# A decoder block with sparse attention on one core: 96 rows in place of 64 in two kinds of score products

## What was changed

The first product of the compressed scores and the window maxima's product over the keys take rows 0 to 95 of both operands in place of 0 to 63. Their stationary operand is `qa_w` in place of `qb`, whose rows 0 to 63 hold the same numbers. Rows 64 to 95 of the keys are zeros: those of `ka_w` were already, those of `keys_a` are set by one more clear of 64 partitions on GpSimd. The sums are the same.

```diff
--- before.py
+++ after.py
@@ -522,6 +522,7 @@
             for t in (consts.qa_w, consts.qa_s):
                 link(nc.gpsimd.memset(t[64:, :, :, :].bitcast(F32), 0.0))
             link(nc.gpsimd.memset(consts.ka_w[64:, :, :].bitcast(F32), 0.0))
+            link(nc.gpsimd.memset(keys_a[64:, :, :].bitcast(F32), 0.0))
             for t in (consts.ka_w, consts.ka_s):
                 link(nc.gpsimd.memset(t[MAX_ROW:MAX_ROW + 1, :, :].bitcast(F32), 1.0))
 
@@ -1329,7 +1330,7 @@
                                      start=True, stop=False, skip_group_check=True)
                     for h in range(HPG):
                         out = front_ps[:, h * P:(h + 1) * P]
-                        nc.tensor.matmul(out, qb[0:HEAD, qr, g * HPG + h, :], cmp_a[0:HEAD, g, :],
+                        nc.tensor.matmul(out, qa_w[0:MAX_ROW, qr, g * HPG + h, :], cmp_a[0:MAX_ROW, g, :],
                                          start=False, stop=False, skip_group_check=True)
                         mm = nc.tensor.matmul(out, qb[:, qr, g * HPG + h, :], cmp_b[:, g, :],
                                               start=False, stop=h == HPG - 1, skip_group_check=True)
@@ -1345,8 +1346,8 @@
                         slots = sorted(j % WR for j in plan.key_tiles(u, WIN))
                         runs = [(at, slot) for at, slot in enumerate(slots) if slot - 1 not in slots]
                         for (first, slot), (end, _) in zip(runs, runs[1:] + [(len(slots), None)]):
-                            mm = nc.tensor.matmul(bank[:, first * P:end * P], qb[0:HEAD, qr, g * HPG + h, :],
-                                                  ka_w[0:HEAD, g, slot * P:(slot + end - first) * P],
+                            mm = nc.tensor.matmul(bank[:, first * P:end * P], qa_w[0:MAX_ROW, qr, g * HPG + h, :],
+                                                  ka_w[0:MAX_ROW, g, slot * P:(slot + end - first) * P],
                                                   start=first == 0, stop=False, skip_group_check=True)
                         for mask, j in ((beyond, i - 2), (causal, i)):
                             if j >= 0:
```

## The program it belongs to

```python
h = rms_norm(x, norm_mix); z = h @ w_in          # 2048 x 1024, one layer
y_ret, y_conv = retention(...), short_conv(...)
# sparse attention, 8 heads of 64, 2 groups of keys and values
k_cmp = rms_norm(compress(k_c, pe_k, w1_k, w2_k), k_gain)     # 127 compressed keys
p_cmp = masked_softmax(einsum('bghsd,bngd->bghsn', qh, k_cmp), cmp_mask)
o_cmp = einsum('bghsn,bngd->bghsd', p_cmp, v_cmp)
# top 8 of 32 blocks of 64 keys by p_cmp -> selected attention o_slc
# window of 256 keys:
p_win = masked_softmax(einsum('bghiqd,bgikd->bghiqk', q_win, kw_band), win_mask)
o = gates[0] * o_cmp + gates[1] * o_slc + gates[2] * o_win
x = x + concat(y_ret, y_conv, o) @ w_out
x = x + square(relu(rms_norm(x) @ w_up)) @ w_down
```

## Where the time went without the edit

| | |
|---|---|
| median of 3 runs | 3548.8 us (3538.61 to 3555.4) |
| span of the profiled execution | 3548.2 us |
| TensorE busy | 3275.4 us (92%) |
| weight loads busy | 2548.7 us (72%) |
| VectorE busy | 1518.4 us (43%) |
| ScalarE busy | 998.4 us (28%) |
| GpSimd busy | 1080.3 us (30%) |
| mean granted TensorE clock | 0.941 of 2.4 GHz |

### Its profile

How to read it: one execution, slowest core, us unless ns; L and a number is a source line. 1 busy time by engine, 2 the same in 40 slices (tenths; PEclk the granted TensorE clock), 3 DMA queues, 4 the chain that set the end, 5 groups by cost and what they waited for, 6 DMA issues and landing times. The chain is left out here.

```text
span 3548.2 us, 42759 instructions
## 1 busy us (share of the span) xinstructions
PE 3275.4 (92%) x15308; PEld 2548.7 (72%) x15308; DVE 1518.4 (43%) x2824; ACT 998.4 (28%) x1652; POOL 1080.3 (30%) x615
## 2 busy tenths in 40 slices
PE   7999997578889889999998969999999999999999
PEld 7999997555545445555546848888788888888887
DVE  3113111145665676666543224335433543353333
ACT  3012000023333444444431012223222322232221
POOL 3222122142332322222001024444444444444442
PEclk9999998557788999999999979999999999999999
DMA  4223223110110100010004333222332242323321
GB/s 170 96 94 114 96 78 91 51 51 32 46 48 32 63 32 32 32 63 7 7 7 161 136 119 131 95 95 95 135 101 95 83 142 99 102 84 120 101 99 59
DMA packets 164983, 291.72 MB, mean 82 GB/s; under 512 B 19167, under 2 KB 126559, under 8 KB 162780
## 3 DMA queue, kind: packets, MB, share of 16 engines
q1 hardware_dynamic: 160252, 273.31, 22.6%
q10 hardware_dynamic: 4608, 16.78, 1.3%
HBM read 239.53 MB, written 50.53 MB: 82 GB/s over the span
## 5 line engine op out<-in xcount | busy, mean ns | idle before, releaser
L1758 POOL TENSOR_TENSOR mlp_down_lo<-mlp_down_raw,mlp_down_hi 128x2048 fp32r<-128x2048 f32 x64 | 298.4, 4663 | 749.5 <-ACT mlp_down_hi L1797 749.5
L1878 DVE TENSOR_TENSOR mlp_y<-mlp_acc,mlp_y 128x512 f32<-128x512 f32 x512 | 344.5, 688 | 199.9 <-PE mlp_acc L1956 195.0
L1956 PE MATMUL mlp_acc<-mlp_down_hi,mlp_f_hi 128*128 128x512 f32 x1024 | 402.2, 393 | 10.3 <-DVE mlp_y L1878 10.3
L1934 PE MATMUL mlp_up<-mlp_hT_hi,mlp_up_hi 128*128 128x512 f32 x1024 | 400.0, 391 | 2.5 <-DVE mlp_hT_lo L1900 2.5
L1956 PE MATMUL mlp_acc<-mlp_down_hi,mlp_f_lo 128*128 128x512 f32 x1024 | 400.0, 391 | 0.0
L1956 PE MATMUL mlp_acc<-mlp_down_lo,mlp_f_hi 128*128 128x512 f32 x1024 | 400.0, 391 | 0.0
L1934 PE MATMUL mlp_up<-mlp_hT_lo,mlp_up_hi 128*128 128x512 f32 x1024 | 399.7, 390 | 0.0
L1934 PE MATMUL mlp_up<-mlp_hT_hi,mlp_up_lo 128*128 128x512 f32 x1024 | 399.7, 390 | 0.0
L1865 DVE TENSOR_TENSOR mlp_f<-mlp_relu 128x512 f32<-128x512 f32 x128 | 134.5, 1052 | 601.5 <-ACT mlp_relu L1804 601.5
L311 PE MATMUL proj_acc<-proj_w_hi,proj_hT_hi 128*128 128x344 f32 x1152 | 371.1, 322 | 10.3 <-issue 9.8
L311 PE MATMUL proj_acc<-proj_w_hi,proj_hT_lo 128*128 128x344 f32 x1152 | 369.0, 320 | 0.0
(11 more groups left out here) (260 smaller groups left out, 5624.1 us busy)
## 6 DMA issues: line engine op xcount, KB each, us to landing
mlp_up_raw<-in_w_up SPq DMA_DIRECT2D x64, 1024.0 KB, 5.1
mlp_down_raw<-in_w_down SPq DMA_DIRECT2D x64, 1024.0 KB, 4.9
proj_w_raw<-in_w_in SPq DMA_DIRECT2D x18, 1376.0 KB, 6.3
z_scratch<-proj_z_out SPq DMA_DIRECT2D x144, 172.0 KB, 1.9
mix_z<-z_scratch SPq DMA_DIRECT2D x16, 1548.0 KB, 6.8
proj_x_tile<-in_x ACTq DMA_DIRECT2D x16, 512.0 KB, 3.9
mixed_scratch<-mix_mixed SPq DMA_DIRECT2D x16, 512.0 KB, 2.9
out_mixed<-mixed_scratch SPq DMA_DIRECT2D x16, 512.0 KB, 4.4
```

The lines of the kernel that those rows point to most:

```text
L1758: nc.gpsimd.tensor_tensor(dn_lo[:, b, :, :], dn_raw[:, :, :], dn_hi[:, b, :, :].bitcast(F32), ALU.subtract).then_inc(dn_lo_done, 1)
L1878: nc.vector.tensor_tensor(y[:, yb, tt, cols], acc[i % AR][:, :], y[:, yb, tt, cols], ALU.add).then_inc(added, 1)
L1934: mm = nc.tensor.matmul(up_ps[t % 2][:, :], w[:, b, k, cols], h[:, k, :], start=k == 0 and w is up_hi and h is h_hi, stop=k == KT - 1 and ...
L1956: mm = nc.tensor.matmul(acc[i % AR][:, :], a[:, b, k, tt * P:(tt + 1) * P], w[:, b, k, c * BANK:(c + 1) * BANK], start=k == 0 and a is f_h ...
```

## Timing with the edit

Faster: a run takes 1.7% less time than it did.

The changed kernel takes 3490.9 us (median of 4 runs, 3488.92 to 3491.9) against 3549.8 us (median of 4, 3538.61 to 3555.4): the ratio is 0.9832 with a 95% interval of 0.9818 to 0.9847, so 59 us or 1.7% faster. The prediction was 3486 us, 3452 to 3518 us. The profiled execution's span is 3487.0 us, 61.2 us under the one of before.

What follows compares the result with a forecast made beforehand. TensorE was taken to set the pace in the mixers' stage; 31 + 5.5 + 26 + 11.5 = 74 us off its row, 0.83 of it kept, 62 us, gave 3486 us, with a range of 3452 to 3518 us.

Steps and rivals of the forecast that it cites:

- What bounds the kernel: Mixers' stage, 727 to 1795 us: TensorE sets the pace, so time taken off its row shows in the end, less waits.
- The compressed scores: Inner spacings from 0.255 to 0.11 us; 31 us over 28 full-clock units and 5.5 us over 4 lower-clock units.
- the two-run maximum: A 384-column window maximum in two runs takes 0.06 us more than in one, putting the 128-column spacing at 0.11 us.
- The window maxima: Each maximum loses 0.27 us at full clock (96, 26 us) or 0.36 us at the lower clock (32, 11.5 us).
- The two signs named for them: A 384-column window product starts 0.23 us after a 512-column one and reaches its mask in 0.18 us.
- How much is kept: Of TensorE's 74 us, 0.83 reaches the end, 62 us; the rest is lost where VectorE reads maxima banks late.
- rival C: The clock rises earlier between 810 and 1240 us, two thirds of 138 lower-level us back: 34 us, 3452 us; chance 0.13.
- the point at which it would be wrong above all: The clock's pattern moving: 100 us of it are worth 37 us.
- B: VectorE becomes the bound in stretches of maxima and latency chains grow: half is kept, 37 us, 3511 us; chance 0.15.
- A: The forecast itself, clock pattern about the same: 3486 us, 3470 to 3502 us; chance 0.62.
- D: Nothing happens, since the exposed load belongs to short rounded products whatever their rows: 3548 us; chance 0.05.
- E: TensorE's saved time turns idle and the clock falls for longer between 810 and 1240 us: slower, 3581 us; chance 0.05.

Runs made afterwards that it cites:

- grouped64: The kernel before, still with 64 rows, with a unit's four 64-row compressed-score products ahead of its four 128-row ones: 3526.7 us, ratio 0.9939.
- sel64: The changed kernel with the 320 maxima over selected keys taking 64 rows in place of 96: 3560.9 us, ratio 1.0034 to the kernel before.
- either part: The kernel before with 96 rows in the compressed scores alone, 3511.5 us (ratio 0.9894), or in the window maxima alone, 3524.5 us (ratio 0.9923).

## Afterwards

### Why the prediction was right, step by step

**What bounds the kernel.** Right: time taken off TensorE's row shows at the end, in all the kernels that did so.

**The compressed scores.** The spacing was put at 0.11 us, between 0.11 and 0.19 us, by the two-run maximum; it is 0.11 us. A unit loses 1.20 us and not 1.1 us: the entry behind the mask gave 0.14 us, as each of the other changes, where 0.1 us was counted, and the step behind the last product comes 0.05 us earlier, which wasn't counted. At the lower clock 1.6 to 1.8 us in place of 1.4 us (the spacing is 0.213 us, as estimated). That makes about 40 us against 36.5 us (of the 1.6 to 1.8 us some 0.2 us are the entry into the window maximum behind it).

**The window maxima.** 0.27 us forecast, 0.27 to 0.29 us measured where nothing else is waited for. The two signs named for them came: 0.23 us behind a 512-column product and 0.18 us to the mask (1615.70, 1615.93, 1616.11). TensorE's busy time in 727 to 1738.5 us is 875.5 us against 954.9 us in 727 to 1795 us: 79 us less against the 74 us of the sum, a part of it by the clock, since a product at the lower clock counts longer.

```profile
727.00:1738.50 1011.50, 875.51 (x3971) 523.40 (x3971) 682.70 (x1642) 427.86 (x994) 265.51 (x336) 0.92 0.10 37
```

**How much is kept.** This is the step that was mis-sized. The prediction took 0.83 of the row's gain at an unmoved clock. Where the clock is at its full level in both kernels, five units (the 27th to the 31st, 785 products in both), the change is worth:

```profile
1585.10:1780.50 195.40, 186.82 (x785) 102.29 (x783) 123.78 (x291) 84.42 (x185) 33.49 (x42) 1.00 0.06 20
```

```profile
1537.80:1724.20 186.40, 177.30 (x785) 100.29 (x784) 125.96 (x293) 84.34 (x185) 34.53 (x43) 1.00 0.06 21
```

9.0 us, 1.8 us for each unit, of 1.20 + 4 x 0.28 = 2.3 us: 0.78. Of these 9.0 us the compressed scores give 6.0 us, all of theirs. The 20 window maxima, taken from the start of the record before each to the start of the step behind its masks, give 3.6 us in place of 5.6 us: eleven are shorter by 0.23 to 0.29 us, nine by 0.18 us down to 0.06 us longer. What takes it back is VectorE's reading of the maxima banks, as the prediction had it. It doesn't show in TensorE's rows but in those of the weight loads, which wait for it more often, before and then after in these units:

```profile
PEld mix_maxima L1361 <- DVE mix_part_max L1212: 5.2, 7, 2.0
```

```profile
PEld mix_maxima L1362 <- DVE mix_part_max L1213: 8.2, 17, 2.0
```
Over the ten units between the 17th and the 31st that have no lower clock in either kernel the mean is 1.6 us, 0.7 of it. In the first 16 units the row's gain is some 40 us and 33.2 us show, but with 64 us less at the lower clock, worth 10 to 29 us by the first price above and 19 us by the second. So there directly kept is only 4 to 23 us of the 40, about 14 us by the second, and TensorE's idle time grew by 18.7 us, 11.3 us of it in the wait for L1249. The prediction looked for VectorE's lateness at the maxima banks alone, and said that no wait was moved. Less was kept than forecast, and the clock, which rival C had and the forecast hadn't, filled the gap: 56.5 us in the stage against 62 us.

So that the time came within 5 us of the forecast is in part luck. Over whole executions the 47 us less at the lower level are worth about 14 us of the 59 us (8 to 22 us), which leaves some 45 us (37 to 51 us) for what the forecast called the direct gain and put at 62 us: two errors of about the same size cancelled. The forecast named this itself, as the point at which it would be wrong above all.

**The rivals.** B, VectorE late, is real in the first tiles (836.61 and 845.18 above). Over the whole stage 56.5 of 79 us show, not half, but without the clock's part the gain lies between B's 37 us and A's 62 us; C came true in part (64 us less at the lower level, where it had 92 us); D is ruled out by the order of the products and by 64 rows in the selected maxima; E, a clock that falls for longer, didn't come: with fewer stalls the clock stayed up longer. The Trainium skill's rule that a weight load runs beside a product in flight only for different row groups ("TensorE: Matmul & The Clock Gate", Part 3) is contradicted by grouped64, where equal rows are 0.11 us apart and the load alone takes 0.19 us. The Trainium skill bears on the mechanism in another place: "TensorEngine Tiling (Array Packing)", Key Properties, says that changing the tiling mode drains TensorE, and its section Available Configurations lists row modes of 128, 64 and 32 rows and none between 64 and 128. The trace agrees: the load of a product with the other kind of rows starts with the product's own record and not before, and 65, 96 and 128 rows act alike. The price here is 0.14 us for each change at 2.4 GHz and some 0.19 us at 1.2 GHz (0.40 less 0.213).

What stays open: which waits take back the rest in the first tiles, beside the two readings by VectorE; and how much of the 33 us there is the clock's, within 10 to 29 us, since no run changed the clock alone.

### What to carry to other kernels

Look at the times from start to start where products of up to 64 rows and of more than 64 alternate: each change costs 0.14 us, with 128 columns as with 384, and an engine that waits inside looks busy. Look for its waits in the rows of the weight loads too. Zero rows up to 65 or more, or another order that keeps equal kinds together, take it away; both did here. And a clock that goes up and down can make a stage gain more, or less, than its own row: compare units at the full clock to see what a change is worth by itself.

### What the runs showed of the hardware that was not expected

A third more rows cost no time, and a third fewer cost 70 us (sel64). The clock of a stretch of some 500 us rose when the stalls went (0.79 to 0.84, and 0.81 with either part), with the same number of products, 1704 and 1703 records. Over all executions the lower level took 401 us before, 383 and 366 us with either part and 354 us with both; with the other order it was 395 us, too near 401 us to tell. And it can be bought: 64 unused products in the first 16 units, which lie for the most part in idle time, raised it by 0.02 in the changed kernel and were worth 10 us; 160 of them raised it by 0.04 and cost 15 us of TensorE's time, and what was left, 4 us, is within the intervals.
